# An expert loop with the modulation gate ahead of the scatter, x in the scatter's banks, and a final norm that reads them

## The diff under test

1. The row `ln_gb[:, 0] + ln_gb[:, 1]` is summed ahead of the loop.
2. At the end of an item VectorE multiplies banks 0 and 1 by the slot's gate and this row, into an fp32 tile `m_yc` (in `work`), one half of 512 columns after the other. ScalarE copies each half rounded into `m_yc_hi`, and VectorE subtracts it from `m_yc` to give `m_yc_lo`. The waits for `split_free` and `sel_kept` go over from ScalarE to VectorE; `yc_weighted` is new, and `yc_high` and `yc_ready` count halves.
3. The four banks of the scatter begin with x (identity times `x_tok`, plain fp32) in place of zeros; the first of these products is issued ahead of the gathers.
4. The last scatter goes half by half: both tiles' columns 0 to 511 when the first half is ready, then the others.
5. The multiplications by the row and the sums behind the loop are gone. ScalarE squares the rows out of PSUM, and the last scaling reads PSUM, in halves of 512 columns.

```diff
+        m_yc = work[:, 0, :]
+        halves = [slice(half * BANK, half * BANK + BANK) for half in range(2)]
...
+        def final_rows(t):
+            return ps[:, 5:8:2, :] if t else ps[:, 2:4, :]
...
 # TensorE
+            def slots_to_rows(t, half, stop):
+                bank = (2, 3, 5, 7)[2 * t + half]
+                rows = m_selt[:, t * P:(t + 1) * P]
+                mm(ps[:, bank, :], rows, m_yc_hi[:, halves[half]], start=False, stop=False)
+                return mm(ps[:, bank, :], rows, m_yc_lo[:, halves[half]], start=False, stop=stop)
...
+            def last_scatter(nth):
+                for half in range(2):
+                    pe.wait_ge(yc_ready, nth * 2 + half)
+                    for t in range(TT):
+                        last = slots_to_rows(t, half, True)
+                        if half:
+                            last.then_inc(rows_summed, 1)
+
+            def rows_begun(t, half):
+                mm(ps[:, (2, 3, 5, 7)[2 * t + half], :], ident, x_tok[:, t, halves[half]], start=True, stop=False)
+
+            rows_begun(1, 0)
             pe.wait_ge(m_tok_saved, 6)
             pe.wait_ge(sel_ready, 1)
             gather(0, 0)
             pe.wait_ge(m_tok_saved, 8)
             gather(1, 6)
-            pe.wait_ge(yc_ready, 1)
-            for bank in (2, 3, 5):
-                mm(ps[:, bank, :], m_zero[:, 0:P], m_zero, start=True, stop=False)
+            rows_begun(0, 0)
+            rows_begun(0, 1)
             pe.wait_ge(m_x_high, 1)
-            mm(ps[:, 7, :], m_zero[:, 0:P], m_zero, start=True, stop=False)
+            rows_begun(1, 1)
...
 # ScalarE
                 def weighted_high():
-                    act.wait_ge(split_free, at.plus(used("moe", 41), 0, 84))
                     act.wait_ge(scattered, e + 1)
-                    act.wait_ge(sel_kept, e + 2)
-                    nc.scalar.activation(m_yc_hi[:, :], ps[:, 0:2, :].rearrange("p b n -> p (b n)"), ACT.Copy,
-                                         scale=m_gate).then_inc(yc_high, 1)
+                    for half in range(2):
+                        act.wait_ge(yc_weighted, e * 2 + half + 1)
+                        nc.scalar.activation(m_yc_hi[:, halves[half]], m_yc[:, halves[half]], ACT.Copy).then_inc(yc_high, 1)
...
             for t in range(TT):
-                act.wait_ge(x_summed.sem, x_summed.after("moe", t))
-                square(x_tok, t, work[:, t, :])
+                act.wait_ge(rows_summed, t + 1)
+                nc.scalar.activation(work[:, t, :].rearrange("p (b n) -> p b n", b=2), final_rows(t), ACT.Square,
+                                     accum_out=stat[:, 24 + t:25 + t]).then_inc(squares.sem, 1)
...
 # VectorE
+            dve.wait_ge(ln_in, 32 * 8)
+            link(V.tensor_tensor(ln_gb[:, 0, :], ln_gb[:, 0, :], ln_gb[:, 1, :], ALU.add))
             with dve.Fori(0, count) as e:
...
                 def weighted_low():
-                    dve.wait_ge(yc_high, e + 1)
-                    V.scalar_tensor_tensor(m_yc_lo[:, :], ps[:, 0:2, :].rearrange("p b n -> p (b n)"), m_gate,
-                                           m_yc_hi[:, :].bitcast(F32), ALU.mult, ALU.subtract).then_inc(yc_ready, 1)
+                    dve.wait_ge(split_free, at.plus(used("moe", 41), 0, 84))
+                    dve.wait_ge(sel_kept, e + 2)
+                    for half in range(2):
+                        V.scalar_tensor_tensor(m_yc[:, halves[half]], ps[:, half, :], m_gate, ln_gb[:, 0, halves[half]],
+                                               ALU.mult, ALU.mult).then_inc(yc_weighted, 1)
+                    for half in range(2):
+                        dve.wait_ge(yc_high, e * 2 + half + 1)
+                        V.tensor_tensor(m_yc_lo[:, halves[half]], m_yc[:, halves[half]],
+                                        m_yc_hi[:, halves[half]].bitcast(F32), ALU.subtract).then_inc(yc_ready, 1)
...
-            def weighted_rows(t):
-                dve.wait_ge(rows_summed, t + 1)
-                for half in range(2):
-                    c = slice(half * BANK, half * BANK + BANK)
-                    ins = V.tensor_tensor(work[:, t, c], ps[:, (2, 3, 5, 7)[2 * t + half], :], ln_gb[:, 0, c], ALU.mult)
-                link(ins)
-
-            def summed_rows(t):
-                V.tensor_tensor(x_tok[:, t, :], x_tok[:, t, :], work[:, t, :], ALU.add).then_inc(x_summed.sem, 1)
...
+                rows = final_rows(t)
+                for i in range(2):
+                    ins = V.scalar_tensor_tensor(work[:, t, halves[i]], rows[:, i, :], stat[:, 22 + t:23 + t],
+                                                 final_g[:, halves[i]], ALU.mult, ALU.mult)
+                    if parts == 2 or i:
+                        ins.then_inc(x_ready.sem, 1)
```

More of the change, by code:

```diff
@@ L386, in build @@
         x_ready = Signal(sem("x_ready"), [(n, 2) for n in ("x1", "x2", "x3", "mc", "x4", "m0", "m1", "m2", "m3")] + [("fin", 3)])
-        x_summed = Signal(sem("x_summed"), [(n, 2) for n in ("mix", "ffn2", "fourier", "moe")])
+        x_summed = Signal(sem("x_summed"), [(n, 2) for n in ("mix", "ffn2", "fourier")])
         tile_summed = Signal(sem("tile_summed"), [(n, 1) for n in
@@ L412, in build @@
         yc_ready = sem("yc_ready")
+        yc_weighted = sem("yc_weighted")
         yc_high = sem("yc_high")
@@ L1569, in gather, with scatter @@
                 last.then_inc(gathered, 1)
-            def scatter(nth, stop=False):
-                pe.wait_ge(yc_ready, nth + 1)
+            def slots_to_rows(t, half, stop):
[3 more added lines that the diff above has]
+                return mm(ps[:, bank, :], rows, m_yc_lo[:, halves[half]], start=False, stop=stop)
+            def scatter(nth):
+                pe.wait_ge(yc_ready, nth * 2 + 1)
                 for t in range(TT):
                     for half in range(2):
[L1576 to L1584, removed]
+                        last = slots_to_rows(t, half, False)
+                last.then_inc(scattered, 1)
+            def last_scatter(nth):
[8 more added lines that the diff above has]
+            rows_begun(1, 0)
             pe.wait_ge(m_tok_saved, 6)
@@ L1603, in next_high @@
                     pe.wait_ge(sel_ready, e + 2)
-                    pe.wait_ge(yc_ready, e + 1)
+                    pe.wait_ge(yc_ready, e * 2 + 1)
                     for half in range(2):
@@ L1633, in _ @@
                     in_second=next_low, after_turn=turned_slots)
-            scatter(count, stop=True)
+            last_scatter(count)
         @block.scalar
@@ L3182, in weighted_low @@
                 def weighted_low():
-                    dve.wait_ge(yc_high, e + 1)
-                    V.scalar_tensor_tensor(m_yc_lo[:, :], ps[:, 0:2, :].rearrange("p b n -> p (b n)"), m_gate,
-                                           m_yc_hi[:, :].bitcast(F32), ALU.mult, ALU.subtract).then_inc(yc_ready, 1)
+                    dve.wait_ge(split_free, at.plus(used("moe", 41), 0, 84))
[7 more added lines that the diff above has]
+                                        m_yc_hi[:, halves[half]].bitcast(F32), ALU.subtract).then_inc(yc_ready, 1)
                 glu("moe", 7, False, 1, at, per_item=7, in_first=next_rows, after_first=weights, before_last=finish,
                     in_last=weighted_low)
-            link(V.memset(stat[:, 0:1], 0.0))
-            dve.wait_ge(ln_in, 32 * 8)
-            link(V.tensor_tensor(ln_gb[:, 0, :], ln_gb[:, 0, :], ln_gb[:, 1, :], ALU.add))
-            def weighted_rows(t):
-                dve.wait_ge(rows_summed, t + 1)
-                for half in range(2):
-                    c = slice(half * BANK, half * BANK + BANK)
-                    ins = V.tensor_tensor(work[:, t, c], ps[:, (2, 3, 5, 7)[2 * t + half], :], ln_gb[:, 0, c], ALU.mult)
-                link(ins)
-            def summed_rows(t):
-                V.tensor_tensor(x_tok[:, t, :], x_tok[:, t, :], work[:, t, :], ALU.add).then_inc(x_summed.sem, 1)
             def mean_square(t):
@@ L3216, in scaled_rows @@
                 link(V.reciprocal(stat[:, 22 + t:23 + t], stat[:, 20 + t:21 + t]))
[L3217 to L3220, removed]
+                rows = final_rows(t)
[4 more added lines that the diff above has]
+                        ins.then_inc(x_ready.sem, 1)
             dve.wait_ge(aux["final_g"], 16)
-            weighted_rows(0)
-            summed_rows(0)
-            weighted_rows(1)
             mean_square(0)
-            summed_rows(1)
-            dve.wait_ge(x_summed.sem, x_summed.after("moe", 1))
             scaled_rows(0, 1)
```

## The computation

```python
def moe_swiglu(h, w_router, b_router, w1, w3, w2):
    ...
    out = jnp.zeros_like(h)
    for e in range(N_EXPERTS):
        out = out + gate[..., e:e + 1] * swiglu(h, w1[e], w3[e], w2[e])
    return out

# second_block, layer 1
x = x + gt1 * (fourier_mix(modulate(rmsnorm(x, g_mix), sh1, sc1)) @ w_fourier[j])
x = x + gt2 * moe_swiglu(modulate(rmsnorm(x, g_ffn), sh2, sc2), ...)
...
return rmsnorm(x, final_g)
```

## Baseline

| | us |
|---|---|
| median of 3 runs (2475.63 to 2478.17) | 2477.53 |
| span of the profiled execution, first to last instruction | 2474.2 |
| PE busy | 2411.2 (97%) |
| DVE busy | 1917.1 (77%) |
| ACT busy | 1472.6 (60%) |
| mean granted clock of TensorE, share of full | 0.986 |

### Its profile

One profiled execution on the slowest core, in us unless ns is written; L12 is line 12 of the kernel. 1 busy time (PEld: TensorE's weight loads), 2 busy tenths in 40 slices (PEclk: granted clock), 3 DMA queues, 4 the chain that ended last, 5 costly groups with the idle time before them and its releaser, 6 DMA issues.

```text
span 2474.2 us, 35106 instructions
## 1 busy us (share of the span) xinstructions
PE 2411.2 (97%) x12642; PEld 2038.0 (82%) x12642; DVE 1917.1 (77%) x2280; ACT 1472.6 (60%) x1783; POOL 109.1 (4%) x157
## 2 busy tenths in 40 slices
PE   8999999999999999988999999999999999999997
PEld 8787888999977788877788878888888888888886
DVE  6667876555578686477897479999999999999998
ACT  4455443454555444454544458787878787878786
POOL 0000000000010000122010000000000000000000
PEclk9999999999999999999999999999999999999999
DMA  7556766656568763576897269999999999999995
GB/s 249 166 181 219 268 238 178 188 156 156 155 149 280 255 205 109 99 127 125 309 374 263 85 233 366 346 358 352 360 349 361 348 357 354 358 350 358 350 358 216
DMA packets 293457, 637.79 MB, mean 258 GB/s; under 512 B 12282, under 2 KB 75189, under 8 KB 293040
## 3 DMA queue, kind: packets, MB, share of 16 engines
q1 hardware_dynamic: 272832, 561.26, 64.6%
q0 software_dynamic: 20528, 75.17, 12.4%
HBM read 630.82 MB, written 1.14 MB: 255 GB/s over the span
## 4 chain that ended last, share of the span: by engine, by line
PE 89%; DVE 4%; DMA 4%; issue 1%; ACT 1%; POOL 1%; DVEq 0%; SPq 0%; ACTq 0%
PE ps L755 27%; PE ps L757 26%; PE ps L756 26%; DMA big<-in_na_rpb 3%; PE ps L902 1%; PE ps L989 1%; DVE w_lo L2238 1%; PE ps L1267 1%; PE ps L1134 1%; PE ps L1150 1%; ACT w_hi L1657 1%; PE ps L1509 1%; PE ps L779 1%; POOL big L721 0%; DVE h_lo L2559 0%
## 5 line engine op out<-in xcount | busy, mean ns | idle before, releaser
L2238 DVE TENSOR_TENSOR w_lo<-raw,w_hi 128x1024 fp32r<-128x1024 f32 x722 | 875.1, 1225 | 438.3 <-ACT w_hi L1657 416.7
L1657 ACT ACTIVATE w_hi<-raw 128x1024 fp32r<-128x1024 f32 x722 | 755.6, 1059 | 643.1 <-PE ps L757 634.6
L755 PE MATMUL ps<-w_hi,x_hi 128*128 128x512 f32 (+1 forms) x1936 | 741.2, 383 | 8.6 <-DVE x_lo L2255 4.0
L757 PE MATMUL ps<-w_hi,x_lo 128*128 128x512 f32 (+1 forms) x1936 | 725.0, 374 | 0.0
L756 PE MATMUL ps<-w_lo,x_hi 128*128 128x512 f32 (+1 forms) x1936 | 723.8, 374 | 0.0
L755 PEld LDWEIGHTS ps<-w_hi,x_hi 128*128 128x128 f32 x1936 | 364.8, 188 | 91.9 <-issue 18.0
L2238 DVE TENSOR_TENSOR w_lo<-big,w_hi 128x1024 fp32r<-128x1024 f32 x336 | 404.2, 1222 | 19.8
L757 PEld LDWEIGHTS ps<-w_hi,x_lo 128*128 128x128 f32 x1936 | 364.5, 188 | 66.6
L756 PEld LDWEIGHTS ps<-w_lo,x_hi 128*128 128x128 f32 x1936 | 365.3, 189 | 61.3 <-issue 1.0
L1657 ACT ACTIVATE w_hi<-big 128x1024 fp32r<-128x1024 f32 x336 | 357.8, 1065 | 94.4 <-PE ps L757 94.2
L755 PE MATMUL ps<-w_hi,h_hi 128*128 128x512 f32 x760 | 297.2, 391 | 1.1
(11 more groups left out here) (419 smaller groups left out, 2153.8 us busy)
## 6 DMA issues: line engine op xcount, KB each, us to landing
raw<-in_moe_w SPq DMA_DIRECT2D x170, 1024.0 KB, 5.3
big<-in_moe_w SPq DMA_DIRECT2D x168, 1024.0 KB, 5.4
big<-in_w_ada POOLq DMA_DIRECT2D x48, 1024.0 KB, 7.5
raw<-in_ffn_w_up SPq DMA_DIRECT2D x44, 1024.0 KB, 5.2
raw<-in_attn_w_in SPq DMA_DIRECT2D x36, 1024.0 KB, 5.0
raw<-in_ffn_w SPq DMA_DIRECT2D x33, 1024.0 KB, 7.3
raw<-in_ret_w_in SPq DMA_DIRECT2D x24, 1024.0 KB, 5.2
raw<-in_ffn_w_down SPq DMA_DIRECT2D x22, 1024.0 KB, 5.0
```

The lines of the kernel that those rows point to most:

```text
L755: mm(dst, lhs[0], rhs[0], start=start, stop=False)
L757: return mm(dst, lhs[1], rhs[0], start=False, stop=stop)
L1657: nc.scalar.activation(w_hi[:, m % SPLIT, :], raw(SLOT_OF[b])[:, h * HALF:(h + 1) * HALF], ACT.Copy).then_inc(hi_ready, 1)
L2238: V.tensor_tensor(w_lo[:, m % SPLIT, :], raw(SLOT_OF[b])[:, h * HALF:(h + 1) * HALF], w_hi[:, m % SPLIT, :].bitcast(F32), ALU.subtract).th ...
```

## Expected

TensorE's weight products were taken to bound the kernel. +10.5 in the loop, -2.8 at the end and 0 ahead of it give +7.7 us: 2477.5 + 7.7 = 2485.2 us, range 2480.0 to 2488.5.

## Measured

Run time stayed within half a per cent, up by 0.35%.

Over six runs each, the changed kernel takes 2483.76 us (2481.03 to 2489.28) and the kernel before 2476.05 us (2472.73 to 2478.17); the ratio is 1.0035, 95% interval 1.0025 to 1.0045. A second comparison, of five rounds, gave 1.0030 (1.0019 to 1.0040). The change is 0.3% slower: small, but both intervals lie clear of 1. The profiled execution's span is 2481.5 us, against 2474.2 before and 2481.9 in the forecast.

What follows compares the result with a forecast made beforehand.

Steps and rivals of the forecast that it cites:

- the seam: Place in the expert loop between two items, where all the loop edits lie; a 1.4 us TensorE stall was forecast.
- H3: Fourth half block of weights of an item; ready about 2337.6, wanted by TensorE at 2337.89, so 0.3 us of slack.
- +10.5 us for seven seams: In the loop, between items: TensorE stalls 1.4 us for H3, 1.5 with the slower first product, seven times.
- H0: First half block of weights of an item; TensorE starts it at 2333.81 in the kernel before.
- the restart: TensorE's first product after a wait lasts 0.49 and not 0.39 us, added to each stall.
- The price of the new product: VectorE's 512-column product out of PSUM with gate and row: 0.75 us, two in a row 1.41.
- -2.8 us at the end: Behind the loop: the last scaling ends at 2468.88 and not 2471.69, a gain of 2.8 us.
- the table load directly ahead of the first square: Sign at the kernel's end: ScalarE, free at 2463.6 after its 1.28 us table load, sets the first square's start.
- 0 ahead of the loop: Row sum hidden in VectorE's waiting, products of x in place of zero products: cost 0, ends 0 to +0.4 us.
- The free seam: Rival, between items: VectorE or ScalarE pass H3 in time, no stall, 2474.7 us; chance 0.17.
- The falling clock: Rival, between items: TensorE's clock falls in each stall, 2 us lost each, 14 more, 2499 us; chance 0.06.
- the 3.3 us between span and median: Whole kernel: median 2477.5 lies 3.3 us above the profiled span 2474.2, taken as fixed.

Runs made afterwards that it cites:

- `dose_512`: Kernel before plus one 512-column VectorE instruction, result unused, between the weighting and H3; items 124.71 us apart against 124.23 before.
- `old_seam`: Changed kernel with the loop's weighting and two waits as before, modulation row left out; items 124.27 us apart against 125.73, end 10.42 us against 11.22.
- `seam_only`: Kernel before with only the new weighting in the loop and the row sum ahead of it; items 125.71 us apart, end 14.33 us.
- `warm`: Changed kernel plus twelve products with unused results between the loop and the last scatter; items 125.70 us apart, end 10.92 us against 11.22.
- `h3_first`: Changed kernel with H3 put ahead of the weighting in both ScalarE's and VectorE's order; items 125.80 us apart against 125.73.
- `clear_seam`: Changed kernel with H3 ahead of ScalarE's copies and VectorE's subtractions, both moved into the next item, and TensorE's last wait filled; 2474.16 us, 0.9990 of before.
- `deferred`: Changed kernel with ScalarE rounding H3 first and VectorE's subtractions moved into the next item's first unit; items 124.41 us apart, end 12.65 us.

## Review

### Why the prediction was right

- **The view that decided.** Shown. The mean (39 us spare on VectorE in 450) would have let the change pass; the timeline of the seam with 0.3 us of slack for H3 gave the sign. `dose_512` confirms the slack in the kernel before (0.26), `old_seam` and `seam_only` that nothing else in the change makes the loss.
- **+10.5 us for seven seams.** Measured 7 x 1.50 = 10.5. The steps stand as forecast to within 0.1 us: products 1.41, ScalarE's halves 1.29 and their start behind the first product, H3's rounding 3.05 us after H0's start (forecast 3.12), H3 started 5.41 us after it (5.49), while the restart and what follows it cost some 0.17 where I had 0.1. The two errors, a stall 0.08 too long and a restart 0.07 too short, cancel in the 1.5, which is luck of some 0.5 us in seven seams. The price of the new product, taken from lines 3219 and 3185 as 0.75, was 0.744. Adding the restart to the stall was right, though I had it from one row.
- **-2.8 us at the end.** Measured -2.67. The steps were right in length and one wrong in cause, and the sign that I had named for it, the table load directly ahead of the first square, didn't show: tile 0 is complete at 2473.79 by 2473.16 + 0.63, later than ScalarE is free (2473.62), since the clock fell from the third product of the scatter on and not from the fifth. `warm` shows both limits 0.3 us apart.
- **0 ahead of the loop.** A term mis-sized: +0.3, within the end of 0.4 that I kept. The step that failed is "plain fp32 products of this shape are 0.43 us apart". They are instructions that are 0.43 apart, and one product of x is two of them, 0.86. The row that I used (line 792) merges instructions, and I read its count as a count of products. The Trainium skill (FP8 and Floating Point Precision, "TensorE Precision Notes") has true fp32 as four passes through the array; four passes of 512 columns at 2.4 GHz are an estimated 0.85 us, with which two instructions of 0.43 us for each product agree. By that page the term would have been seen.
- **The Trainium skill on the fixed cost of PSUM reads** (VectorE: DVE Perf Modes, "The TRN2 errata") would have taken an estimated 0.26 us from the gain at the end. The scalings of two halves out of PSUM take 1.41, as from SBUF before; the trace doesn't show the extra cost.
- **The rivals.** The free seam did not occur. The falling clock did, at one seam of one experiment with waits of 1.8 us, and in none with waits of 1.2; its price per fall was 1.7 us, where I had 2.
- **Span and median.** The span was forecast at 2481.9 and is 2481.5. That it is so close is in part luck: the stretches that the change touches sum to 10.75 - 2.67 = +8.1 us, and an execution that came to the loop 0.8 us sooner takes them back to 7.3. The median is 2483.76, where I had 2485.2. The term that failed is the 3.3 us between span and median, for which I set one execution's span against the median of three. In each run on record the time is 1.8 to 2.0 us above that run's own span, and with three more runs the median of the kernel before came down from 2477.53 to 2476.05. The difference of the medians, 7.7 us, is the one forecast.

### What to carry to other kernels

When work is added to an engine that feeds the bottleneck, look for the one item of the feed that stands behind it in the order, and compare its slack at that place with the added length, hand-overs included; the engine's mean load says nothing on this. If the stretch is too long, moving it past one item only moves the wait (`h3_first`); spreading its pieces over several places, so that what is added at each stays under the slack there, removes it (`clear_seam`). A gain behind a loop is had once, a loss in it as often as it turns.

### What the runs showed of the hardware

- At the full clock a product of plain fp32 operands, 128 rows by 512 columns, appears as two instructions 0.43 us apart; of the rounded format it is one, 0.23 us to the next.
- A wait of TensorE costs 0.29 to 0.33 us more than the view of waits counts (three kernels with 0.19, 0.81 and 1.17 us of wait each). Of this 0.16 is the overlap of successive products, which the view's lengths hide, and 0.11 the slower first product.
- In the loop the granted clock fell after one wait of 1.8 us out of seven of equal length in one execution, and stayed at 1.00 through 35 waits of 1.2 us in five executions.
- At the last scatter the length of the wait alone doesn't tell when the clock falls. After 2.5 us all eight products but the first, which takes 0.50, stayed at 0.39 to 0.40 us in `dose_512`, while in the kernel before the sixth took 0.56 and the last two 0.63. After 3.10 us it was the third that took 0.63 (changed), and after 4.11 us all of them were slow (`deferred`). Where products with unused results filled the wait, all eight were at the full clock. The ends in the table contain this, up to some tenths of a us.
- ScalarE's square out of PSUM (1024 columns) takes 1.02 us and from SBUF 1.06, and two scalings of 512 columns take 1.41 from either.
